# An encoder block on eight cores: gates computed tile by tile, most queries beside the first attention tile, one bias moved from TensorE to VectorE

**Profile.** One profiled execution on the slowest core, in us unless ns is written; L12 is line 12 of the kernel. 1 busy time (PEld: TensorE's weight loads), 2 busy tenths in 40 slices (PEclk: granted clock), 3 DMA queues, 4 the chain that ended last, 5 costly groups with the idle time before them and its releaser, 6 DMA issues.

```text
span 2690.7 us, 50653 instructions; the slowest of 8 cores (2654.5 to 2690.7 us)
## 1 busy us (share of the span) xinstructions
PE 2521.5 (94%) x17296; PEld 1220.5 (45%) x17296; DVE 1049.5 (39%) x1899; ACT 1365.9 (51%) x2334; POOL 440.7 (16%) x596
## 2 busy tenths in 40 slices
PE   5999989899799999999999999999999999999898
PEld 2444434344344444444444444444444444444333
DVE  3333201012343454345444543453444354435532
ACT  2222246465366556656565666556655655655211
POOL 3011012012210221122112211221131122102200
PEclk9889989999899999999999999999999999999999
DMA  9966387955883363346234532543264336322542
GB/s 187 188 133 142 85 215 165 184 144 195 191 162 99 142 212 116 97 146 228 99 99 160 198 115 83 198 173 108 82 221 147 110 101 244 123 93 79 212 131 96
DMA packets 164290, 397.10 MB, mean 148 GB/s; under 512 B 23936, under 2 KB 72832, under 8 KB 159952
## 3 DMA queue, kind: packets, MB, share of 16 engines
q1 hardware_dynamic: 104304, 308.48, 35.3%
q0 software_dynamic: 59744, 85.39, 16.5%
HBM read 357.09 MB, written 88.64 MB: 166 GB/s over the span
## 4 chain that ended last, share of the span: by engine, by line
PE 82%; DMA 8%; DVE 3%; issue 2%; ACT 2%; POOL 1%; SPq 1%; DVEq 0%; ACTq 0%; POOLq 0%
PE psf L958 23%; PE psf L973 12%; PE psf L881 12%; PE psf L855 8%; PE psf L913 5%; DMA g_scr<-gst 5%; PE psf L937 4%; PE psf L925 4%; PE psf L816 2%; PE psf L789 2%; PE psf L801 2%; PE psf L813 2%; PE psf L862 2%; PE psf L865 1%; PE psf L887 1%
## 5 line engine op out<-in xcount | busy, mean ns | idle before, releaser
L1038 ACT ACTIVATE Pt<-psf,cst 128x512 bf16<-128x512 f32 x1160 | 733.8, 684 | 354.8 <-PE psf L855 351.8
L958 PE MATMUL psf<-mT,Wr 128*128 128x512 bf16 x2816 | 702.3, 381 | 8.2 <-DVE tg L1267 3.9
L1041 ACT ACTIVATE Pt<-psf 128x512 bf16<-128x512 f32 (+1 forms) x572 | 322.4, 591 | 362.3 <-DVE psf L1155 218.8
L881 PE MATMUL psf<-kvv,Pt 128*128 128x129 bf16 x5664 | 442.1, 222 | 22.8 <-DVE ybb L1198 7.3
L881 PEld LDWEIGHTS psf<-kvv,Pt 128*128 128x128 bf16 x5664 | 368.1, 98 | 187.7 <-issue 68.2
L958 PEld LDWEIGHTS psf<-mT,Wr 128*128 128x128 bf16 x2816 | 239.3, 98 | 300.0 <-issue 96.5
L973 PE MATMUL psf<-Wr,hidT 128*128 128x512 bf16 x1408 | 352.9, 380 | 0.5 <-issue 0.2
L855 PE MATMUL psf<-qt,kvk 64*128 64x512 bf16 x1416 | 277.1, 387 | 26.1 <-ACT Pt L1041 13.3
L913 PE MATMUL psf<-Zt,Wg 128*128 128x512 bf16 x1024 | 257.9, 388 | 21.6 <-ACT gst L1050 21.6
L1267 DVE SCALAR_TENSOR_TENSOR tg<-tg,psf 128x512 f32<-128x512 f32 x176 | 120.7, 686 | 308.0 <-ACT tg L1068 308.0
L1155 DVE SCALAR_TENSOR_TENSOR psf<-wtab,psf 128x512 f32<-128x512 f32 x256 | 165.0, 690 | 114.1 <-PE psf L855 113.7
(11 more groups left out here) (116 smaller groups left out, 2119.1 us busy)
## 6 DMA issues: line engine op xcount, KB each, us to landing
Wr<-w_scr SPq DMA_DIRECT2D x320, 512.0 KB, 4.2
g_scr<-gst SPq DMA_DIRECT2D x128, 256.0 KB, 5.0
sgG<-g_scr SPq DMA_DIRECT2D x64, 512.0 KB, 12.3
kvv<-v_scr POOLq DMA_DIRECT2D x16, 1032.0 KB, 8.3
xt<-x SPq DMA_DIRECT2D x32, 512.0 KB, 7.2
kvk<-k_scr POOLq DMA_DIRECT2D x16, 1024.0 KB, 5.3
h<-x SPq DMA_DIRECT2D x32, 512.0 KB, 5.6
out<-h SPq DMA_DIRECT2D x32, 512.0 KB, 3.2
```

What stands on the lines that cost most here:

```text
L881: ins = pe.matmul(PS3[:, ob, oo:oo + 129], lhsT=Pt[n % 2][:rows, s, qb * 128:(qb + 1) * 128], rhs=va, start=(it["first"] and ri % 3 == 0), ...
L958: ins = pe.matmul(bank(rbank(name)), lhsT=w[:, c * 256 + f % 2 * 128:c * 256 + (f % 2 + 1) * 128], rhs=mT[:, c, :], start=(c == 0), stop=( ...
L1038: act.activation(out=Pt[n % 2][:, half, :], in_=PS3[:, sbank(n, half), :], func=AF.Exp, scale=0.125, bias=cst[:, col:col + 1]).then_inc(a_ ...
L1041: act.activation(out=Pt[n % 2][:rows, half, :], in_=PS3[:rows, sbank(n, half), :], func=AF.Exp, scale=0.125).then_inc(a_p, 1)
```

**Starting point.**

- time, median of 3: 2681.95 us (2678.82 to 2736.79)
- the profiled execution, and its span on the slowest core: 2692.48 us, 2690.7 us
- spans of the eight cores: 2654.5 to 2690.7 us
- TensorE busy: 2521.5 us, 94% of the span
- VectorE, ScalarE, GpSimd busy: 1049.5 (39%), 1365.9 (51%), 440.7 us (16%)
- chain that ended last: TensorE 82%, DMA 8%, VectorE 3%

**Reference program.**

```python
# per core: x [4096, 1024], 16 meta tokens ahead of it; weights shared
proj = rms_norm(h) @ w_in                      # [*, 4352]: qa ka va qb kb vb ga gb
y_a  = differential attention: 4 heads x 2 maps of width 64, v of width 128, ALiBi over all keys,
       softmax(s1) - lam * softmax(s2), then rms_norm per head
y_b  = windowed attention: 8 heads on 2 kv heads, window 128 (own block and both neighbours),
       16 meta keys for all, ALiBi bias -slope*|dist|, -inf outside the window, a sink per head
merged = sigmoid(ga) * (y_a @ w_branch_a) + sigmoid(gb) * (y_b @ w_branch_b)
h = h + merged @ w_out
h = h + (silu(n @ w_ff_gate) * (n @ w_ff_up)) @ w_ff_down      # n = rms_norm(h), width 2816
out = rms_norm(h)[16:]
```

**Patch.**

- Gate products are no longer computed for all tiles beside attention 0 and kept in DRAM. Each tile's 16 gate products come right ahead of, and between, its branch products, in the fill behind the attention of that tile; their tanh stays in SBUF in five buffers. Their weights are eight more streamed units per tile (50 instead of 42), and the normalised tile Zt of tiles 1 to 7 is stored in DRAM and read back into one buffer.
- Only tile 0's queries are computed in the first stage. The 56 query products of tiles 1 to 7 become the fill beside attention 0, and VectorE evicts them instead of ScalarE.
- The bias of branch B is added by VectorE from an f32 table, in place on the scores in PSUM; the identity products go.
- The host hands the weights over laid out by partitions, so each casting DMA reads rows of 8 KB and writes rows of 4 KB (before: reads of 1 or 2 KB, and 256 B for Wqb). The two gain vectors come laid out by partitions as well. The casts are spread differently over the steps.

```diff
-        for h in range(4):
-            job("Q", t, h, "a")
+        if t == 0:
+            for h in range(4):
+                job("Q", t, h, "a")
         if t < 7:
             order.append(("turn", 8 + 4 * t))
-        for r in range(4):
-            job("QB", t, r, "a")
+        if t == 0:
+            for r in range(4):
+                job("QB", t, r, "a")
...
-                                  grp=grp, rows=16 if ty < 0 else 128, bias=False, nb=nbias, head_start=False,
+                                  grp=grp, rows=16 if ty < 0 else 128, bias=(ty >= 0), nb=nbias, head_start=False,
                                   tile_start=False))
                 n += 1
+                nbias += 1 if ty >= 0 else 0
...
-        for t in range(8):
-            for f in range(8):
-                for br in range(2):
-                    for part in range(2):
-                        yield "G", t, f, br, part
-        yield ("gates_done",)
+        for t in range(1, 8):
+            for i in range(8):
+                for part in range(2):
+                    yield "Q", t, i, part
         return
+    ahead = NSG - 1
+    for f in range(ahead):
+        for br in range(2):
+            for part in range(2):
+                yield "G", T, f, br, part
     for f in range(8):
         for br in range(2):
+            if f + ahead < 8:
+                for part in range(2):
+                    yield "G", T, f + ahead, br, part
             yield "Y", T, f, br
...
-    w_in = din("w_in", [D, PROJ_W])
-    w_ba = din("w_branch_a", [512, D])
-    w_bb = din("w_branch_b", [512, D])
-    w_out = din("w_out", [D, D])
-    w_g = din("w_ff_gate", [D, DFF])
-    w_u = din("w_ff_up", [D, DFF])
-    w_d = din("w_ff_down", [DFF, D])
-    n_mix = din("norm_mix", [D])
-    n_ffn = din("norm_ffn", [D])
+    w_k, w_v, w_q, w_qb = [din(n, [128, 4096]) for n in ("w_k", "w_v", "w_q", "w_qb")]
+    w_kvb = din("w_kvb", [128, 2048])
+    w_units = din("w_units", [UNITS, 128, 2048])
+    n_mix = din("norm_mix", [128, 8])
+    n_ffn = din("norm_ffn", [128, 8])
...
-    Wq = A1.alloc("Wq", [128, 8, 512], BF16)
-    Wqb = A1.alloc("Wqb", [128, 8, 512], BF16)
...
-    G = Arena(nc, area_g, SBUF_HI)
-    G.n = 200
-    Zt = [G.alloc("Zt", [128, 8, 512], BF16) for _ in range(8)]
-    Wg = G.alloc("Wg", [128, 8, 2048], BF16)
-    gst = [G.alloc("gst", [128, 512], F32) for _ in range(4)]
...
+    G = Arena(nc, area_g, qst_at)
+    G.n = 200
+    Zt = [G.alloc("Zt", [128, 8, 512], BF16) for _ in range(8)]
+    assert G.off <= hid_at
+    G.off = hid_at
+    Wq = G.alloc("Wq", [128, 8, 512], BF16)
+    Wqb = G.alloc("Wqb", [128, 8, 512], BF16)
+    Q = Arena(nc, qst_at, SBUF_HI)
+    Q.n = 500
+    qst = [Q.alloc("qst", [128, 4, 512], BF16) for _ in range(4)]
...
-    sgH = [H.alloc("sgG", [128, 2, 512], F32) for _ in range(5)]
-    sgG = sgD + sgH
+    sgG = [H.alloc("sgG", [128, 2, 512], F32) for _ in range(NSG)]
...
-                if it["br"] == "B" and it["grp"] == first_b:
-                    pe.wait_ge(d_tab, 32)
...
-                    if blk >= 0:
-                        for g in range(2):
-                            pe.matmul(PS3[:, sbank(n, g), :], lhsT=ident[:, :], rhs=bwt[:, it["ty"], g, :],
-                                      start=True, stop=False, skip_group_check=True)
                     for g in range(2):
                         ins = pe.matmul(PS3[:rows, sbank(n, g), :].rearrange("p (r q) -> p r q", q=128),
                                         lhsT=KTb[g * 64:(g + 1) * 64, c0:c0 + rows],
-                                        rhs=QTb[T % 2][g * 64:(g + 1) * 64, :, q0:q0 + 128], start=(blk < 0), stop=True,
-                                        skip_group_check=True)
+                                        rhs=QTb[T % 2][g * 64:(g + 1) * 64, :, q0:q0 + 128], start=True, stop=True)
...
+            elif k == "Q":
+                t, i, part = st[1:]
+                name = st[:3]
+                if part == 0:
+                    claim(name)
+                wq = Wq if i < 4 else Wqb
+                for c in range(4 * part, 4 * part + 4):
+                    ins = pe.matmul(bank(rbank(name)), lhsT=wq[:, c, i % 4 * 128:(i % 4 + 1) * 128], rhs=Zt[t][:, c, :],
+                                    start=(c == 0), stop=(c == 7))
+                if part == 1:
+                    ins.then_inc(t_job, 1)
             elif k == "G":
-                t, f, br, part = st[1:]
+                T, f, br, part = st[1:]
                 name = st[:4]
                 if part == 0:
                     claim(name)
+                if f == 0 and br == 0 and part == 0 and T > 0:
+                    pe.wait_ge(d_z, 16 * T)
+                w = weights(unit(T, "G", f // 2, br))
                 for c in range(4 * part, 4 * part + 4):
-                    ins = pe.matmul(bank(rbank(name)), lhsT=Wg[:, c, br * 1024 + f * 128:br * 1024 + (f + 1) * 128],
-                                    rhs=Zt[t][:, c, :], start=(c == 0), stop=(c == 7))
+                    ins = pe.matmul(bank(rbank(name)), lhsT=w[:, c * 256 + f % 2 * 128:c * 256 + (f % 2 + 1) * 128],
+                                    rhs=Zt[0][:, c, :], start=(c == 0), stop=(c == 7))
...
+                T, f, br, part = st[1:]
                 act.wait_ge(t_job, ring[st[:4]]["j"] + 1)
-                g = 2 * q + br
-                if g >= 4:
-                    act.wait_ge(d_gst[g % 4], 16 * (g // 4))
-                act.activation(out=gst[g % 4][:, :], in_=bank(rbank(st[:4])), func=AF.Tanh, scale=0.5).then_inc(a_free, 1)
+                if f >= NSG:
+                    act.wait_ge(p_m, 8 * T + f - NSG + 1)
+                act.activation(out=sgG[f % NSG][:, br, :], in_=bank(rbank(st[:4])), func=AF.Tanh, scale=0.5).then_inc(a_free, 1)
...
-                    off = 384 - 128 * (it["blk"] - 4 * it["T"])
-                    ve.scalar_tensor_tensor(out=sb, in0=wtab[:, off:off + 512], scalar=-8.0 * SLOPE_A[it["h"]],
-                                            in1=sb, op0=ALU.mult, op1=ALU.add).then_inc(v_b, 1)
+                    if it["br"] == "A":
+                        off = 384 - 128 * (it["blk"] - 4 * it["T"])
+                        ve.scalar_tensor_tensor(out=sb, in0=wtab[:, off:off + 512], scalar=-8.0 * SLOPE_A[it["h"]],
+                                                in1=sb, op0=ALU.mult, op1=ALU.add).then_inc(v_b, 1)
...
+                    else:
+                        ve.scalar_tensor_tensor(out=sb, in0=bwt[:, it["ty"], :], scalar=(1.0, 1.0 / 16.0)[s],
+                                                in1=sb, op0=ALU.mult, op1=ALU.add).then_inc(v_b, 1)
...
+            elif k == "Q" and st[3] == 1:
+                t, i, part = st[1:]
+                qb = (2 * t + i // 4) % 4
+                ve.wait_ge(t_job, ring[st[:3]]["j"] + 1)
+                if i % 4 == 0 and t >= 2:
+                    ve.wait_ge(d_qst[qb], 16 * (t // 2))
+                ve.tensor_copy(out=qst[qb][:, i % 4, :], in_=bank(rbank(st[:3]))).then_inc(v_free, 1)
...
-                slot, use = gate_slot(T, f)
+                sg = sgG[f % NSG]
                 ve.wait_ge(t_job, ring[st]["j"] + 1)
-                if br == 0:
-                    ve.wait_ge(d_sg[slot], 16 * use)
-                ve.scalar_tensor_tensor(out=sgG[slot][:, br, :], in0=sgG[slot][:, br, :], scalar=1.0, in1=bank(rbank(st)),
+                ve.wait_ge(a_free, freed(("G", T, f, br)))
+                ve.scalar_tensor_tensor(out=sg[:, br, :], in0=sg[:, br, :], scalar=1.0, in1=bank(rbank(st)),
                                         op0=ALU.add, op1=ALU.mult).then_inc(v_free, 1)
...
+                po.dma_start(out=Wqb[:].rearrange("p c n -> p (c n)"), in_=w_qb).then_inc(d_wqb, 16)
...
+            n = 1024 if u in (43, 49) else 2048
+            po.dma_start(out=w_scr[u][:, 0:n], in_=w_units[u][:, 0:n]).then_inc(d_scr[u // 6], 16)
...
-            elif kb >= 12 and kb % 2 == 0:
-                cast_unit((kb - 12) // 2)
+            elif kb >= 14 and kb % 2 == 0:
+                cast_unit((kb - 14) // 2)
...
+            elif k == "Q" and st[3] == 1 and st[2] in (1, 4, 7):
+                po.wait_ge(t_job, ring[st[:3]]["j"] + 1)
+                cast_unit(10 + (st[1] - 1) * 3 + st[2] // 3)
+            elif k == "gu" and st[1] == 0 and st[3:] == (0, 1) and st[2] < 15:
+                po.wait_ge(t_job, ring[st[:4]]["j"] + 1)
+                cast_unit(35 + st[2])
...
-        sp.dma_start(out=gmix[:], in_=n_mix.rearrange("(c p) -> p c", p=128), allow_slow_non_contiguous=True).then_inc(d_id, 16)
+        sp.dma_start(out=gmix[:], in_=n_mix).then_inc(d_id, 16)
...
+                if t > 0:
+                    sp.wait_ge(v_zh, 5 + 4 * t)
+                    sp.dma_start(out=z_scr[t].rearrange("p (c n) -> p c n", n=512), in_=Zt[t][:]).then_inc(d_zst, 16)
...
+        load_unit(0)
         for st in steps:
             k = st[0]
-            if k == "G" and st[4] == 1:
-                t, f, br = st[1:4]
```

(140 more changed lines are left out.)

166 lines of the change are left out of this document (48 added, 118 removed).

**Forecast.** TensorE, busy 94% of the span, was taken to bound nearly everything the change touches. The terms -41 + 10 - 18 - 10 - 15 - 5 + 20 summed to -59 us, giving 2623 us, range 2575 to 2675 us.

**Outcome.** Run time stayed within half a per cent, up by 0.3%.

The changed kernel takes 2685.92 us against 2680.23 us for the kernel before in the same comparison; the ratio is 1.003, with a 95% interval from 1.0016 to 1.0043. It is slower, by 6 to 8 us, and not faster by 59. An eight-core execution of any kernel here at times has a die (four cores) at a lower clock; the medians that follow leave such executions out, and means over "undisturbed dies" leave out only the die. The medians are 2684.1 us for the changed kernel and 2677.6 us for the one before; the times of the experiments are medians of this kind, and two of them (experiments 1 and 5) rest on one execution. Since they ran beside the kernel before on other occasions (2674.9 us for experiments 1, 3, 4 and the first of 6, 2674.2 us for the others), kernels are compared by their ratios to it.

The account below looks back on a forecast made before the run.

Parts of the forecast that it names:

- the bias of branch B: Branch B scores: removing 188 identity products saves 41 us on TensorE, with 10 us of new waits set against it.
- the gates' way through DRAM: Stretch from 680 to 1000 us: the chain no longer waits for gates read back, 18 us back.
- the allowance for new waits: Branch B: each score waits through one more engine, VectorE; with fill beside it, 10 us added.
- its way to the other side: Branch B scores queue behind VectorE evictions, uncovered by fill: 130 us against 41 saved, about 2740 us; chance of slower 0.06.
- -15 (start): Kernel start: the scattered gain vector holds the chain 14 us and Wqb comes late; 15 us back.
- -5 (clock): First stage: fewer dense products at a clock of 0.82, 5 us saved.
- +20 (tile borders): First stage: neighbouring transposed blocks make the next keys wait for VectorE, about 3 us for each of seven tiles, 20 us added.
- attention 0: Beside attention 0: 27 us of gaps up to 680 us, partly behind full gate buffers; 10 us back.
- The cause named first: Kernel start: the scattered gain vector holds the chain for 14 us, part of the 15 us expected back there.

Follow-up runs that it names:

- experiments 1: Kernel before with only the bias of branch B moved to VectorE, its 188 identity products gone: 2671.4 us (one execution) against 2674.9 us.
- 5: Changed kernel with the first stage's transposed blocks spread and eight buffers for x instead of four: 2668.1 us (one execution), ratio 0.9977 to the kernel before.
- 3: Changed kernel with the first stage's transposed blocks of tiles 1 to 7 spread behind separate value products: 2674.3 us, ratio 0.9998 to the kernel before.
- 4: Changed kernel with each casting DMA split into four, writing rows of 1 KB again: 2676.2 us, ratio 1.0006 to the kernel before.
- the first of 6: Changed kernel with all fill beside attention 0 held to the attention's pace, including queries ahead of the first scores: 2691.9 us, ratio 1.0064 to the kernel before.

**Why the prediction was wrong.**

It forecast 2623 us, in 2575 to 2675, and the kernel took 2685.9 us, with a ratio to the kernel before of 1.003 (1.0016 to 1.0043).

**The main cause: what was taken from TensorE came back as waits and as half clock, at two places that the prediction priced at little or nothing.** If only products had gone and moved, the traced cores would have come down from 2662 to 2612 us in the mean; they stand at 2669 us. Of the 57 us between, 22 are new gaps on TensorE and 32 are time lost to a lowered clock. The forecast of 59 us less missed by some 67 us. By the runs and the traces' stages, about 18 of them lie in the bias of branch B (31 us forecast, 12.6 measured; 27 if it is judged on the kernel before), 30 in the first stage (nothing forecast, 30 lost), 14 in the gates' way through DRAM (28 forecast, 14 come), and the last 5 in the middle tiles and the last fill.

**The bias: the allowance for new waits failed.** The prediction took 41 us for the 188 identity products and allowed 10 us for new waits, because fill stands beside the branch. The first number was about right, they held TensorE for 49.8 us. The second was the step that failed. With only the bias moved to VectorE the old kernel took 2671.4 us (one execution) against 2674.9 us, 3.5 us less; with the bias moved back to TensorE the changed kernel took 1.0077 of the kernel before instead of 1.0030, 12.6 us more. So 37 to 46 us of the 50 were given back, some four times the allowance. With the bias moved alone, gaps on TensorE rose by 22 us and the time lost to a lowered clock by 19 us. A part of it is what the prediction named as its way to the other side, in a milder form: an item of branch B (scores, two additions of 0.69 us, two exponentials of 0.6 us, values) lasts longer than its own work on TensorE plus the fill at hand. Where the fill at hand runs out and the next needs the branch's results, TensorE stands still: in the changed kernel above all in branch B of tile 0 (11 waits, 8.8 us, and 31 to 38 us at half clock; with the bias on TensorE at most 7 us). The prediction looked at the mean, TensorE busy 94% with fill always there, and not at such places. Where all of the new gaps lie was not traced.

**The first stage: its terms summed to nothing, and it cost 30 us.** For it the prediction had -15 (start) -5 (clock) +20 (tile borders). Without the 97 us of query products the first scores should have come at 241 us instead of 338; they came at 271 us. Gaps up to there rose from 40 to 60 us and the time lost to the clock from 6 to 20 us. The steps that failed here are the clock's term, which has the wrong sign, and a term for late x, which is missing. The gates' way and attention 0 had -18 -10. Without the bias, all of this together ran at 1.0077 of the kernel before (1.0047 to 1.0106), 21 us to the bad and not 28 to the good. Term by term:

- *Gaps at the tile borders of the first stage, +20 us.* Right in place and nearly in size: five waits of 2.95 us and one of 1.66 us, 16.4 us, where two transposed blocks now stand together (on four cores the second of them is longer, see the next point). What was left out is what follows them: at every one of the 2.95 us the granted clock drops to 0.5, its lower level of 1.2 GHz. With the blocks spread the ratio to the kernel before fell from 1.0030 to 0.9998, 9 us.
- *Late x, not foreseen.* The first stage has two thirds of its products left and asks for x at a higher rate through the same four buffers (the last block is asked for at 189 to 206 us instead of 230 to 237 us on the cores at full clock). ScalarE waited 18 to 39 us for x before and 84 to 99 us after. On four of eight cores a gap of 12.4 to 18.8 us stands near 112 us, where the others have 3 to 4 us; these four took 2677.3 to 2683.7 us, the others 2654.3 to 2658.9 us. With eight buffers, and the blocks spread, the ratio fell to 0.9977 (one execution).
- *The start, -15 us.* Some 9 us of it came: the key products of tile 1 began at 66.8 us in the mean instead of 75.7 us. The cause named first was wrong: the small gain vector landed after 14.1 us when it was read as scattered words and after 13.0 us when it lay in rows. On the chain its line was the last of the first loads to land and hid what it waited with, the blocks of x. The wait for Wqb, 4.6 us, did go, and at the other end of the stage a wait of 6.6 to 9.8 us for the bias tables came.
- *The clock, -5 us.* The wrong sign. Time lost to the clock over the whole kernel was 36 us before, on cores without the stretch at 0.812, and is 68 us after.
- *The gates' way through DRAM, -18 us, and attention 0, -10 us.* Half of it came. With the bias on TensorE the stage from the first scores to the end of tile 0's fill was 14 us shorter than its products account for, and its gaps fell from 40 to 28 us. With the bias on VectorE the gaps are 33 us, and 13 us more of clock is lost: 97 us of queries are too little fill for the attention of tile 0, and its branch B ran without any.

**What the clock did.** The term for "dense products at a clock of 0.82" came from an exception. On cores 4 and 5 of the profiled execution before, the clock stood at 0.812, between its two levels, for some 160 us of unbroken products in the first stage, and cost 30 us there; on five other cores the same products ran at full clock, on core 0 at 0.98. In the 19 other executions of that kernel that the medians beside the experiments rest on, no core's mean clock was below 0.981, where these two had 0.976 and 0.975. The Trainium skill, page "TensorE: Matmul & The Clock Gate", Part 1, describes a peak-current limiter that takes a whole die to 13/16 when three of its cores run dense matmuls. The level is that of this trace; the reach is not, which here was two of a die's four cores. In the profiled execution with eight buffers for x it was again two at a time, cores 0 and 1 for most of the time from 36 to 950 us, and cores 2 and 3 from 1972 us on. In the profiled execution of the changed kernel no core stood at that level; that its first stage is broken by gaps need not be the reason, since cores 0 and 1 just named had gaps too, of 6.5 and 7.1 us near 113 us.

The half level was granted for 65 to 82 us a core before and for 125 to 149 us after. The same page of the Trainium skill says that "the default state is throttled, and activity releases the throttle"; the trace agrees, with the score products of branch B at 0.61 us instead of 0.39 us once gaps of about 1 us between them had begun (the bias moved alone, core 0).

**What half clock costs seems to depend on who waits.** In branch B of tile 0 the clock stood at half for 31 to 38 us. Holding the queries back so that the branch had fill beside it raised the clock of that stretch from 0.87 to 0.96, and the kernel did not get faster (a ratio of 1.0056, 1.0034 to 1.0079). In that stage 16 us less were lost to the clock and gaps grew by 6 us, yet it took as long as before: there, it seems, the chain through VectorE and ScalarE sets the pace. Behind the gaps of the first stage TensorE has work waiting, and the lost clock should be lost time. How much of the time given back is gaps and how much is clock can therefore be read from the sums only as an upper bound for the clock's share.

Open is what exactly held back x near 112 us. Constants, a store of a normalised tile and a cast share the DMA engines there. Casting in rows of 1 KB instead of 4 KB (ratio 1.0006) left a late block of up to 12.3 us (18.8 us before that edit), so the size of the casts' packets is at most a part of it; with eight buffers for x a gap of 6.6 to 15.6 us was left near 100 us; the constants were not moved in any run. Of the 30 us of the first stage, spreading the blocks and eight buffers account for 9 and 6 us.

**What to carry to other kernels.**

Work taken off the busiest engine and put into a dependent chain is worth only what the chain can be covered with where it is longest: look for the place in each period where the independent work runs out, not at the mean busy share. When a stage loses products, recount its loads: the same four buffers that fed it before may be too few. And where TensorE sets the pace, count a new gap for more than itself: in the first stage here 20 us of new gaps stood beside 14 us more lost to the clock.

**What the runs showed of the hardware that was not expected.**

- Each gap of 2.95 to 3.7 us between products in the first stage, four or five on every one of the eight cores, had a stretch of 3.4 to 6.8 us at half clock that began within it or up to 1.3 us behind it; a gap of 1.7 to 1.9 us had one on six of eight cores.
- A granted clock of 0.812 fell on two cores of a die at a time: on cores 4 and 5 for 160.6 us before, and with eight buffers for x on cores 0 and 1 (841 to 851 us) and later on cores 2 and 3 (746 to 767 us).
- A 4 KB load issued among the first blocks of x landed after 13.0 us even when it was one row per partition, against 14.1 us as scattered words (slowest cores; on core 2 it was 14.1 us against 13.9 us).
- Casting DMAs from DRAM to DRAM that read rows of 8 KB went out in packets of 32 KB that took 2.4 to 6.0 us each (median 3.8 us, core 2, 70 to 250 us), where before they were packets of 1 KB of 0.10 us in the median; x came no sooner for it (medians of 9.2 to 11.4 us to landing, 7.2 to 9.1 us before). Of the weights, all of Wqb had landed at 51.9 us instead of 64.4 us (core 5).
